# Logarithm ahead of the level-5 exponential in a gated linear attention layer, with product halves moved between two levels

## The edit

ScalarE takes the logarithm of the next step directly behind the exponential that it reads, with a wait inside the engine in place of a semaphore of its own, and the exponential of level 5 behind both. VectorE forms log f and the running sums of the next step ahead of the operand of level 5. The shares move one half product from behind level 5 to behind level 4.

```diff
             if st == LAST:
                 share = (2, 2, 2, 2, 2, 0, 0, 0)
             else:
-                share = (2, 2, 2, 1, 0, 2, 1, 0) if len(units) == 5 else (2, 2, 2, 1, 1, 2, 2, 0)
+                share = (2, 2, 2, 1, 1, 1, 1, 0) if len(units) == 5 else (2, 2, 2, 1, 2, 1, 2, 0)
...
-            def small_exp(st):
+            def log1p_exp(st):
 
                 t = HT_[st % 2]
                 act.wait_ge(sem("hg_abs"), st + 1)
-                act.activation(t[:, :, :], t[:, :, :], ACT.Exp, scale=-1.0).then_inc(sem("hg_small"), 1)
-
-            def log1p(st):
-
-                t = HT_[st % 2]
-                act.wait_ge(sem("hg_small"), st + 1)
+                link(act.activation(t[:, :, :], t[:, :, :], ACT.Exp, scale=-1.0))
                 act.activation(t[:, :, :], t[:, :, :], ACT.Ln, bias=ONES[:, 0:1]).then_inc(sem("hg_ln"), 1)
...
                     keys(st + 1)
-                    small_exp(st + 1)
+                    log1p_exp(st + 1)
                 level_exp(7 * st + 5)
-                if more:
-                    log1p(st + 1)
                 between(3)
...
                 level_scores(st, 3)
                 if more:
-                    level_operand(7 * st + 5)
                     log_f_and_sums(st + 1)
                 else:
...
                     normed_heads(0)
-                    level_operand(7 * st + 5)
+                level_operand(7 * st + 5)
                 level_scores(st, 4)
```

More of the change, by code:

```diff
@@ L1666, in _ @@
             mod_next(14)
-            small_exp(0)
-            log1p(0)
+            log1p_exp(0)
             take_product(("q", 0, 0))
```

## The program it belongs to

```
z, q, i, g   = products of the layer's input with column groups of w_in_c
log f        = min(z, 0) - log1p(exp(-|z|))          # log sigmoid
k            = sigmoid(-z)
p            = running sum of log f inside chunks of 128 tokens
state        = chunkwise recurrence with exp(p) and exp(-p)
inside chunk = for half sizes h = 64, 32, 16, 8, 4, 2, 1:
               scores of right halves against left halves, with exp(p - p at the border)
```

## Baseline

| what | value |
|---|---|
| median of 3 runs | 2409.46 us (2406.43 to 2411.46) |
| the profiled execution's own time | 2409.46 us |
| its span in the profile | 2407.7 us |
| TensorE matmul busy | 2212.5 us (92%) |
| VectorE busy | 1089.0 us (45%) |
| ScalarE busy | 667.6 us (28%) |
| GpSimd busy | 828.0 us (34%) |
| 570 to 1065 us, where the eight steps lie: TensorE busy | 483.78 of 495 us |
| same stretch: VectorE, ScalarE, GpSimd busy | 282.79, 235.82, 141.83 us |
| TensorE waits in that stretch: on VectorE's operands of the levels | 10.0 us in 9 waits, the longest 2.1 us |
| a table load of ScalarE | 1.28 us |

### One profiled run, no edit

How to read it: one execution, slowest core, us unless ns; L and a number is a source line. 1 busy time by engine, 2 the same in 40 slices (tenths; PEclk the granted TensorE clock), 3 DMA queues, 4 the chain that set the end, 5 groups by cost and what they waited for, 6 DMA issues and landing times. The chain is left out here.

```text
span 2407.7 us, 27766 instructions
## 1 busy us (share of the span) xinstructions
PE 2212.5 (92%) x11591; PEld 1771.3 (74%) x11591; DVE 1089.0 (45%) x1645; ACT 667.6 (28%) x1029; POOL 828.0 (34%) x389
## 2 busy tenths in 40 slices
PE   5999997878999999997898889999998999999997
PEld 3887776855676767886755667888887577888886
DVE  2114568562656565657885533111127673111113
ACT  3223323324545454542202323000113343100101
POOL 1422013411323232335400225554554254554453
PEclk7999999989999999998999989999999999999999
DMA  9332222413111111113111112323223222323222
GB/s 298 72 107 71 71 65 84 109 60 122 36 36 36 36 36 36 36 53 97 40 53 35 53 36 70 105 88 104 90 93 97 71 88 70 105 88 105 88 97 79
DMA packets 174796, 187.45 MB, mean 78 GB/s; under 512 B 25600, under 2 KB 153936, under 8 KB 174544
## 3 DMA queue, kind: packets, MB, share of 16 engines
q1 hardware_dynamic: 164720, 175.42, 23.2%
q10 hardware_dynamic: 9376, 8.16, 1.2%
q0 software_dynamic: 576, 2.10, 0.2%
HBM read 183.56 MB, written 2.10 MB: 77 GB/s over the span
## 5 line engine op out<-in xcount | busy, mean ns | idle before, releaser
L2927 POOL TENSOR_TENSOR weights_lo<-weights_raw,weights_hi 128x2048 fp32r<-128x2048 f32 (+1 forms) x104 | 471.3, 4532 | 827.7 <-ACT weights_hi L1391 615.0
L673 PE MATMUL ring<-input_hi,weights_hi 128*128 128x512 f32 x784 | 305.4, 390 | 0.0
L675 PE MATMUL ring<-input_hi,weights_lo 128*128 128x512 f32 x784 | 305.0, 389 | 0.0
L674 PE MATMUL ring<-input_lo,weights_hi 128*128 128x512 f32 x784 | 305.0, 389 | 0.0
L2772 DVE CAST weights_hi<-weights_raw 128x2048 fp32r<-128x2048 f32 (+1 forms) x72 | 89.1, 1237 | 379.3 <-PE ring L675 173.9
L2918 POOL TENSOR_TENSOR h_w<-h_p 128x512 f32<-128x512 f32 x56 | 74.3, 1327 | 424.6 <-PE ring L979 313.9
L952 PE MATMUL obank<-acts,weights_raw 128*128 128x512 f32 x384 | 180.8, 625 | 4.5 <-issue 3.0
L674 PEld LDWEIGHTS ring<-input_lo,weights_hi 128*128 128x128 f32 x784 | 147.2, 188 | 30.8 <-issue 0.2
L675 PEld LDWEIGHTS ring<-input_hi,weights_lo 128*128 128x128 f32 x784 | 147.2, 188 | 30.7
L673 PEld LDWEIGHTS ring<-input_hi,weights_hi 128*128 128x128 f32 x784 | 147.2, 188 | 30.6 <-issue 0.2
L961 PE MATMUL obank<-weights_raw,acts 128*128 128x256 f32 x640 | 143.1, 381 | 0.0
(11 more groups left out here) (459 smaller groups left out, 4441.7 us busy)
## 6 DMA issues: line engine op xcount, KB each, us to landing
weights_raw<-in_w_ada SPq DMA_DIRECT2D x24, 1024.0 KB, 5.4
weights_raw<-in_ffn_w_gate SPq DMA_DIRECT2D x22, 1024.0 KB, 5.2
weights_raw<-in_ffn_w_up SPq DMA_DIRECT2D x22, 1024.0 KB, 5.1
weights_raw<-in_w_in_c SPq DMA_DIRECT2D x20, 1024.0 KB, 5.2
weights_raw<-in_ffn_w_down SPq DMA_DIRECT2D x16, 1024.0 KB, 5.0
weights_raw<-in_w_in_ab SPq DMA_DIRECT2D x9, 1024.0 KB, 7.6
weights_raw<-in_ev_w_in SPq DMA_DIRECT2D x8, 1024.0 KB, 5.8
weights_raw<-in_od_w_in SPq DMA_DIRECT2D x8, 1024.0 KB, 5.8
```

Source lines behind the costliest of these rows:

```text
L673: pe.matmul(o, hi[:, k, ms], xh[:, k, t0:t0 + n], start=k == 0, stop=False)
L674: pe.matmul(o, hi[:, k, ms], xl[:, k, t0:t0 + n], start=False, stop=False)
L675: last = pe.matmul(o, lo[:, k, ms], xh[:, k, t0:t0 + n], start=False, stop=k == KD - 1)
L2927: pool.tensor_tensor(W_LO[slot][:, 0:kt, :], WR[:, slot, 0:kt, :], w_hi[:, 0:kt, :], ALU.subtract).then_inc(sem("w_lo"), 1)
```

## Measured

New time over old: 1.0078, so slower.

The changed kernel takes 2426.14 us in the median (2424.63 to 2426.52, 4 runs) against 2407.94 us for the kernel before (4 runs); the ratio is 1.0078 with a 95% interval of 1.0065 to 1.0090. It is slower by 18 us, where 5.5 us were forecast.

The account below looks back on a forecast made before the run. The prediction took TensorE as the bound, with only its idle gaps to win or lose; gaps and lower clock summed to plus 5 to 8 us, giving 2415 us, range 2410 to 2421.

Parts of the forecast that it names:

- its own sum of 5 to 8: Forecast loss over the seven steps: 1.5 to 2.8 us in steps 0 and 4, perhaps 1 in step 2, 0.4 in four others.
- TensorE bounds the stretch and only its gaps count: In the stretch where the change acts, TensorE is the bound and only its short idle times, such as 2.13 us, matter.
- the logarithm ends 1.4 us behind the start of level 4: In step 0 ScalarE's logarithm, moved ahead of level 5's exponential, ends near 629.9 us instead of 631.85; level 4 starts at 628.47.
- the chain from log f to the sums keeps its 6.4 us: VectorE's chain from log f to the running sums still lasts 6.4 us, so level 5's operand is ready 9.2 us behind level 4's start.
- the lower clock behind the long gap adds 1.7 to 3 us in each five-unit step: Behind the gap of about 3.8 us ahead of level 5, slower TensorE matmuls add 1.7 to 3 us per five-unit step.
- a small gap in the six-unit steps costs only itself: In four six-unit steps TensorE reaches level 5 after 8.8 us and loses about 0.4 us each, with no clock term.
- the product halves only move: The change removes no work; a half product of 3.5 us on TensorE moves from behind level 5 to behind level 4.
- The prediction's own way to a time that is not slower: Clock does not fall behind the new gap, steps 0, 2, 4 come out even: 2411 us; chance 0.36 within 0.2%, 0.07 faster.

## Afterwards

### Why the prediction was wrong

The main cause of the 18 us is VectorE's new order. With it the operand of level 5 stands behind the whole chain of log f and the running sums, and TensorE, with one or two half products to do behind level 4, stands 4.56 us ahead of level 5 in three steps and 1.09 us in four; its waits over the eight steps grow from 10.0 to 23.9 us. With VectorE's order alone put back the kernel took 2413.72 us (ratio 1.0029), with level 5 starting at once; with the new order kept and one more half product ahead of level 5 it took 2406.78 us (0.9998), and the waits were back at 10.2 us.

The prediction had this mechanism and its direction, and was wrong in the size: it forecast plus 5.5 us, the low end of its own sum of 5 to 8, and a range up to 2421. Step by step, with the durations of the profiled execution:

- That TensorE bounds the stretch and only its gaps count: it held. VectorE's and ScalarE's busy time did not change (1089.0 and 667.6 us before, 1089.9 and 667.6 after).
- That the logarithm ends 1.4 us behind the start of level 4: it held, 631.97 - 630.51 = 1.46 us.
- That the chain from log f to the sums keeps its 6.4 us: **this step failed.** It took 7.23 us. The chain starts 1.84 us earlier against level 4 (1.57 us behind its start, before 3.41), and so it comes beside both of GpSimd's operations for level 6, which start when level 4 is done. Before, they were over 0.7 us after log f had begun; now two scans of 1.22 and 0.66 us take 1.80 and 1.45, while log f, which ran beside a GpSimd operation before, takes 1.76 instead of 2.32. The operand of level 5 let TensorE start 10.05 us behind level 4 instead of 9.2, and the gaps came out at 4.56 and 1.09 us instead of 3.8 and 0.4: 5.0 us more over the seven steps.
- That the lower clock behind the long gap adds 1.7 to 3 us in each five-unit step: **the term was too small** in two of the three steps. The forecast took it from a gap of 2.13 us in the kernel before, behind which only half a product was slow. Behind 4.56 us the level was slow as well: 3.67 - 1.90 and 6.03 - 3.65, together 4.2 us in step 0, 4.4 in step 2, 2.8 in step 4.
- That a small gap in the six-unit steps costs only itself: **this step failed too.** Behind 1.09 us half a product took 5.36 us instead of 3.67 in three of the four steps, 1.7 us each; the prediction gave no reason for leaving the clock out there.
- That the product halves only move: it held. With the new shares alone the kernel took 2407.06 us (1.0003).

How the loss divides: with the gaps filled by matmuls of no use, which end about when the operand is there, the kernel took 2415.17 us (1.0041), with the granted clock at 1.00 over the eight steps. So about 9 us of the 18, give or take 5, are the lower clock behind the gaps, and the other half is the time that TensorE stands. That half is smaller than the 13.9 us by which the waits grew, because the kernel before also lost to the clock: in its profiled execution the work behind its own gaps took 1.7 us too long in steps 0 and 4 and over 3 us in step 2, and that part goes as well when the gaps are filled. The prediction's own way to a time that is not slower, 2411 us if the clock does not fall, did not come out either: with the clock held at 1.00 the kernel still took 2415.17 us, as the operand came later than forecast.

ScalarE's order costs about 7 us where VectorE's is the old one (the 2413.72 us above), with waits of 3.3 to 3.4 us ahead of level 6 where 2 us stood. That is no share of the 18 us by itself: with both new orders and one more half product ahead of level 5 nothing was lost. VectorE's new order with ScalarE's old one was not run.

How the clock's 9 us divide among the steps is not known for the median. In the profiled execution the slow matmuls come to 16.5 us (11.4 in the five-unit steps, 5.1 in the six-unit steps), and it took 6.7 us more than the median, with the lowest mean granted clock of the 21 executions on record (0.956, the others 0.957 to 0.962). So the clock terms above are larger there than in most executions, and how far the prediction's 1.7 to 3 us fell short in the median stays open.

### What to carry to other kernels

When a chain of work is moved on one engine, its length from the old trace holds only if it keeps its neighbours: check what the other engines do at its new time, here GpSimd beside VectorE. A gap on a TensorE that is otherwise busy can cost more than itself, since the matmuls behind it can run at half the clock, so price each new gap with the slow matmuls that the trace shows behind gaps of that length, and small ones too. If an operand must come late, move independent matmul work ahead of it until the wait is covered: here 3.5 us of it per step was worth 19 us in all.

### What the runs showed of the hardware

VectorE and GpSimd took turns. In step 0 of the changed kernel GpSimd's operation begins at 632.59, while log f runs, and ends at 634.73, which is 0.89 us behind log f's end at 633.84 (alone it takes 1.04); the scan that begins at 634.01 ends at 635.81, 1.08 us behind GpSimd's end (alone 1.22); the next GpSimd operation ends 0.84 us behind that scan. Each seems to wait for the other to be done rather than to run more slowly. The Trainium skill, page "SBUF — State Buffer", section "Who interferes with whom", says that a VectorE instruction with two inputs in SBUF contends with a GpSimd instruction that reads SBUF, over a read interface that they share; this trace agrees, with scans of 1.80 and 1.45 us beside GpSimd and 1.19 and 0.65 us without it in the same chain. With VectorE's order alone put back the chain of step 0 ran beside no GpSimd operation and took 5.84 us in all, with scans of 1.22 and 0.67 us, against 7.23.

TensorE's clock has two levels in these rows: granted 1.00 (2.4 GHz) and 0.50 (1.2 GHz). It was 0.50 from 642 to 646 us behind the gap of 4.56 us, and 1.00 in the same part of the step with the gap filled by matmuls whose results nobody reads. The Trainium skill, page "TensorE: Matmul & The Clock Gate", section "What's actually happening", says that the throttled state is the default and activity releases it; the filled gap agrees with that. Gaps of one length did not always cost the same: behind 0.85 us the work was slow in step 2 of the kernel before (granted clock 0.56 from 752 to 756 us) and not in its other six such gaps, and behind 1.09 us the changed kernel's clock was 0.50 from 708 to 710 us in step 1 and stayed at 1.00 in step 5.
